# Second attention: the gate products of the interleaved mix first, four of its units in the first two rounds

### Which function is being tuned?

```python
def hybrid_mixer(h, w_in, fox_f_bias, fox_qk_g, dsa_qk_g, w_br_fox, w_br_dsa, w_out, rope_a, rope_i, top_k):
    z = h @ w_in
    (fq, fk, fv, ff, dq, dk, dv, iq, ik, iw, ga, gb) = jnp.split(z, split_points, axis=-1)
    ...
    ya = fox_attention(fq, fk, fv, log_f).reshape(B, S, FOX_WIDTH)       # 8 heads of 64, causal, with forget gates
    ...
    yb = dsa_attention(dq, dk, dv, iq, ik, iw, top_k).reshape(B, S, DSA_WIDTH)
    merged = jax.nn.sigmoid(ga) * (ya @ w_br_fox) + jax.nn.sigmoid(gb) * (yb @ w_br_dsa)
    return merged @ w_out

# dsa_attention, for one block of 128 queries: an index score picks the top_k = 128 keys of each query
dots = jnp.einsum('bqhd,bkd->bqhk', iqb, ik) * idx_scale
score = jnp.einsum('bqh,bqhk->bqk', iwb, jax.nn.relu(dots))
score = jnp.where(admissible[None], score, -jnp.inf)
_, sel = lax.top_k(score, top_k)
```

### What does the change do?

All eight gate slabs of `mixa2` come first, in the order of blocks 0, 3, 2, 1, and the four projections behind them. The first two slabs (block 0, four units, 16 quarters) are multiplied in rounds 0 and 1, in banks 3 and 4, which the turns use from round 2 on; the first two turns wait for the gates' tanh, which frees these banks. The gates of blocks 1 to 3 are kept in `part2`, where the results will stand, and `gsig3` goes. `FILL2` and `SELECTED` are spread anew; units in a round, before: none in rounds 0 to 4, then 1, 1, 1, 1, 2, 2, 2, 3, 3, 3, 3, 2, 0; after: 2, 2, 0, 0, 0, 2, 2, 2, 2, 2, 2, 1, 2, 1, 1, 1, 1, 1. ScalarE does a round's filling but its last unit ahead of the copy in the middle of the round, and VectorE leaves a round's last unit to the next round.

```diff
@@ -176,7 +176,6 @@
         dkT = t4("dkT", 40, 1)
         dvrow = sb("dvrow", [P, NT, 64], F32, R + 42 * KB)
         iqT = t4("iqT", 46, 2)
-        gsig3 = t4("gsig3", 46, 2)
         ikT = t4("ikT", 50, 1)
         sel = t4("sel", 52, 4, F32R)
         selx = t4("selx", 52)
@@ -363,24 +362,31 @@
         UNITS2 += [("dsa", i, cc) for i in range(NT) for cc in range(2)]
         BLOCKS2 = [i + 1 for _, i, _ in UNITS2]
         TURNS2 = [sum(BLOCKS2[:u]) for u in range(len(UNITS2) + 1)]
-        FILL2 = [0] * 6 + [1, 2, 3, 4, 6, 8, 10, 13, 16, 19, 22, 24, 24]
+        FILL2 = [0, 2, 4, 4, 4, 4, 6, 8, 10, 12, 14, 16, 17, 19, 20, 21, 22, 23, 24]
         N_SELECT = 2 + 2 * (TOPK // 8)
-        SELECTED = [0, 0, 4, 12, 20, 27, 34, 40, 46, 57, 68, 78, 88, 96, 102, 102, 102, 102, 102]
+        SELECTED = [0, 0, 0, 4, 8, 10, 23, 36, 49, 59, 70, 79, 87, 95, 102, 102, 102, 102, 102]
         at_qk, at_max, at_exp, at_nrm, at_tr, at_pt, at_pv, at_hi, at_done = (
             {ph: sem(f"{ph}_{w}") for ph in ("nsa", "fd")} for w in ("qk", "max", "exp", "nrm", "tr", "pt", "pv", "hi", "done"))
         mb_g, mb_p, mb_sig, mb_m = (sem(n) for n in ("mb_g", "mb_p", "mb_sig", "mb_m"))
         ma_g, ma_p, ma_sig, ma_m, ma_t, ma_hi = (sem(n) for n in ("ma_g", "ma_p", "ma_sig", "ma_m", "ma_t", "ma_hi"))
         masks_ready = sem("masks_ready")
-        BRANCH = [(0, 0), (0, 1), (1, 0), (1, 1), (0, 2), (1, 2), (2, 0), (2, 1), (2, 2), (3, 0), (3, 1), (3, 2)]
+        BLOCK_ORDER = {"mixb1": (0, 1, 2, 3), "mixa2": (0, 3, 2, 1)}
+        BRANCH = {"mixb1": [(0, 0), (0, 1), (1, 0), (1, 1), (0, 2), (1, 2), (2, 0), (2, 1), (2, 2), (3, 0), (3, 1), (3, 2)],
+                  "mixa2": [(n, q) for n in BLOCK_ORDER["mixa2"] for q in (0, 1)] + [(n, 2) for n in BLOCK_ORDER["mixa2"]]}
 
         def branch_done(done, name, n, c, step):
 
-            return (done, n + (5 if name[-1] == "2" else 1)) if c == 0 else (w_used, AT[name] + BRANCH.index((n, step)) + 1)
+            if c == 0:
+                return done, BLOCK_ORDER[name].index(n) + (5 if name[-1] == "2" else 1)
+            return w_used, AT[name] + BRANCH[name].index((n, step)) + 1
+
+        def branch_bank(name, n, c, step):
+            return 3 + c if name == "mixa2" and n == 0 and step < 2 else 6 + c
 
         def branch_gate(name, n, c):
             if name == "mixb1":
                 return (gsig2 if n == 1 else gsig)[:, c, :]
-            return (gsig3 if n == 1 else gsig2)[:, c, :]
+            return gsig2[:, c, :] if n == 0 else part2[2 * n + c]
 
         MOD_UP0 = [1] * 8 + [0] * 8
         MOD_UP1 = [0] * 4 + [1] * 8 + [0] * 4
@@ -502,7 +508,7 @@
 
                 s = AT[name]
                 if name in ("mixb1", "mixa2"):
-                    for n, step in BRANCH:
+                    for n, step in BRANCH[name]:
                         load_next(s, cols(w, 4 * step, gate + 256 * n, P) if step < 2 else cols(wp, 0, 256 * n, P))
                         s += 1
                     return
@@ -859,26 +865,34 @@
 
             def branch(name, d, k0, k1, outs, outs_ready):
 
-                (n, step), c = BRANCH[d // 2], d % 2
-                s, before = AT[name] + d // 2, 8 if name[-1] == "2" else 0
+                (n, step), c = BRANCH[name][d // 2], d % 2
+                s, before, x = AT[name] + d // 2, 8 if name[-1] == "2" else 0, BLOCK_ORDER[name].index(n)
                 if k0 == 0:
                     if c == 0:
                         pe.wait_ge(w_split, s + 1)
-                    if d < 2 and name == "mixa2":
-                        pe.wait_ge(ix_relu, len(UNITS))
+                    if name == "mixa2":
+                        if step == 0 and x == 1:
+                            pe.wait_ge(ix_relu, len(UNITS))
+                        elif step == 0 and x > 1:
+                            pe.wait_ge(mb_sig, before + 2 * (x - 1) + c + 1)
+                        elif step == 2 and x == 0:
+                            pe.wait_ge(mb_sig, before + 6 + c + 1)
+                            pe.wait_ge(*outs_ready)
+                        elif step == 2:
+                            pe.wait_ge(mb_m, before + 2 * (x - 1) + c + 1)
                     elif (n, step) in ((1, 0), (0, 2)):
                         pe.wait_ge(mb_sig, before + (1 if step == 0 else 3) + c)
                     elif step == 0 and n >= 2 or (n, step) == (1, 2):
                         pe.wait_ge(mb_m, before + 2 * (n - 1) + c + 1)
                     elif step == 2:
                         pe.wait_ge(mb_sig, before + 2 * n + c + 1)
-                    if (n, step) == (0, 2):
+                    if name == "mixb1" and (n, step) == (0, 2):
                         pe.wait_ge(*outs_ready)
                 hi, lo = slab(s)
                 rhi, rlo = (hhi, hlo) if step < 2 else outs
                 for k in range(k0, k1):
                     kk = 4 * step + k if step < 2 else k
-                    mm = three(ps[:, 6 + c, :], hi[:, k, P * c:P * c + P], lo[:, k, P * c:P * c + P],
+                    mm = three(ps[:, branch_bank(name, n, c, step), :], hi[:, k, P * c:P * c + P], lo[:, k, P * c:P * c + P],
                                rhi[:, kk, :], rlo[:, kk, :], kk == 0, kk == (7 if step < 2 else 3))
                 if k1 == 4 and k1 > k0:
                     if c == 1:
@@ -1024,6 +1038,8 @@
                         pe.wait_ge(at_nrm["fd"], u + 1)
                     if t >= 2:
                         pe.wait_ge(at_pt["fd"], t - 1)
+                    else:
+                        pe.wait_ge(mb_sig, 8 + t + 1)
                     for p in range(2):
                         for g in range(2):
                             mm = pe.transpose(ps[:, 3 + t % 2, (2 * g + p) * P:(2 * g + p + 1) * P],
@@ -1062,12 +1078,17 @@
                         index_unit(2 * r)
                     if r < n:
                         score_pair(r, 0)
+                    if r < 2:
+                        filler(r, 0, quarters // 2)
                     for j in range(nb + 1):
                         if j == (nb + 1) // 2:
                             if 2 * r + 1 < len(UNITS):
                                 index_unit(2 * r + 1)
                             if r < n:
                                 score_pair(r, 1)
+                        if r < 2:
+                            filler(r, quarters // 2, quarters)
+                            continue
                         if j < nb:
                             turn(r - 2, j)
                         filler(r, quarters * j // (nb + 1), quarters * (j + 1) // (nb + 1))
@@ -1501,7 +1522,7 @@
                     if r < n:
                         if r % 2:
                             high(AT["mixb1"] + r // 2 + SLOTS)
-                        (m, step), c = BRANCH[r // 2], r % 2
+                        (m, step), c = BRANCH["mixb1"][r // 2], r % 2
                         if step == 1:
                             sc.wait_ge(*branch_done(mb_g, "mixb1", m, c, 1))
                             if m >= 2:
@@ -1557,20 +1578,20 @@
                         sc.wait_ge(ix_acc, SUMS[u - 1])
                     sc.activation(rel[u % 2][:, :, 0:w], ps[:, 6:8, 0:w], ACT.Relu, scale=32 ** -0.5).then_inc(ix_relu, 1)
 
-                def filled(r):
-                    for d in range(FILL2[r], FILL2[r + 1]):
-                        (n, step), c = BRANCH[d // 2], d % 2
+                def filled(units):
+                    for d in units:
+                        (n, step), c = BRANCH["mixa2"][d // 2], d % 2
                         if c == 1:
                             high(AT["mixa2"] + d // 2 + SLOTS)
                         if step == 1:
                             sc.wait_ge(*branch_done(mb_g, "mixa2", n, c, 1))
-                            if n >= 2:
-                                sc.wait_ge(mb_m, 8 + (1 if n == 2 else 5) + c)
-                            sc.activation(branch_gate("mixa2", n, c), ps[:, 6 + c, :], ACT.Tanh, scale=0.5).then_inc(mb_sig, 1)
+                            sc.activation(branch_gate("mixa2", n, c), ps[:, branch_bank("mixa2", n, c, 1), :], ACT.Tanh,
+                                          scale=0.5).then_inc(mb_sig, 1)
 
                 n = len(UNITS2)
                 for r in range(n + 2):
                     nb = BLOCKS2[r - 2] if r >= 2 else 0
+                    units = range(FILL2[r], FILL2[r + 1])
                     if r >= 4 and r % 2 == 0:
                         outputs(r // 2 - 2)
                     if 2 * r < len(UNITS):
@@ -1583,9 +1604,10 @@
                                 index_relu(2 * r + 1)
                             if r < n:
                                 exponentials(r, 1)
+                            filled(units[:-1])
                         if j < nb:
                             copy_turned(r - 2, j)
-                    filled(r)
+                    filled(units[-1:])
                 outputs(7)
 
             def forget():
@@ -2012,7 +2034,7 @@
```

(15 more changed lines are left out.)

### What did one profiled run look like?

The page is one execution under the profiler, slowest core; times in us unless marked ns, Lnnn a source line. Parts: engine busy times, 40 slices in busy tenths (PEclk is TensorE's granted clock), DMA queues, the critical chain, the costliest instruction groups (busy, mean ns, idle before and its releaser), DMA issues.

```text
span 2088.4 us, 25917 instructions
## 1 busy us (share of the span) xinstructions
PE 2011.7 (96%) x9460; PEld 1577.6 (76%) x9460; DVE 927.1 (44%) x1500; ACT 730.9 (35%) x1213; POOL 789.8 (38%) x333
## 2 busy tenths in 40 slices
PE   7999899999999999998899999998889999999999
PEld 5778555588888888887788888774556888888887
DVE  5753655433632443556662105676972432111211
ACT  5233445433432332332223224525444333222221
POOL 3365321144454345334443443230122433444442
PEclk8999999999999999999999999997999999999999
DMA  6345021134657467447543343230021433343441
GB/s 165 91 114 139 21 51 41 35 91 111 181 131 199 124 168 201 125 130 200 158 103 81 100 111 71 51 81 21 22 60 42 107 95 81 95 104 83 101 100 61
DMA packets 156614, 211.16 MB, mean 101 GB/s; under 512 B 15432, under 2 KB 133736, under 8 KB 156392
## 3 DMA queue, kind: packets, MB, share of 16 engines
q1 hardware_dynamic: 140672, 166.37, 32.0%
q10 hardware_dynamic: 15848, 43.51, 7.0%
HBM read 206.69 MB, written 2.10 MB: 100 GB/s over the span
## 4 chain that ended last, share of the span: by engine, by line
PE 48%; issue 32%; POOL 13%; DVE 5%; ACT 1%; ACTq 0%; POOLq 0%; DVEq 0%
PE ps L595 15%; PE ps L597 14%; PE ps L596 14%; POOL wlo L559 12%; DVE top L2180 1%; DVE score L2182 1%; PE ps L1008 1%; DVE ps L2074 1%; PE ps L1029 0%; PE ps L1049 0%; PE ps L856 0%; PE ps L762 0%; PE ps L638 0%; PE ps L1044 0%; DVE score L2165 0%
## 5 line engine op out<-in xcount | busy, mean ns | idle before, releaser
L559 POOL TENSOR_TENSOR wlo<-raw,whi 128x1024 fp32r<-128x1024 f32 (+1 forms) x317 | 774.4, 2460 | 1239.1 <-ACT whi L1294 1210.3
L595 PE MATMUL ps<-hhi,whi 128*128 128x512 f32 x1488 | 595.6, 400 | 16.1 <-POOL wlo L559 12.1
L597 PE MATMUL ps<-hhi,wlo 128*128 128x512 f32 x1488 | 583.2, 392 | 0.0
L596 PE MATMUL ps<-hlo,whi 128*128 128x512 f32 x1488 | 582.7, 392 | 0.0
L1294 ACT ACTIVATE whi<-raw 128x1024 fp32r<-128x1024 f32 x309 | 316.3, 1053 | 392.1 <-PE ps L597 364.8
L595 PEld LDWEIGHTS ps<-hhi,whi 128*128 128x128 f32 x1488 | 281.7, 189 | 88.2 <-issue 18.9
L597 PEld LDWEIGHTS ps<-hhi,wlo 128*128 128x128 f32 x1488 | 281.3, 189 | 60.0
L596 PEld LDWEIGHTS ps<-hlo,whi 128*128 128x128 f32 x1488 | 281.9, 189 | 56.2 <-issue 1.4
L595 PE MATMUL ps<-hidhi,whi 128*128 (+1 forms) x608 | 236.6, 389 | 0.0
L597 PE MATMUL ps<-hidhi,wlo 128*128 (+1 forms) x608 | 236.5, 389 | 0.0
L596 PE MATMUL ps<-hidlo,whi 128*128 (+1 forms) x608 | 236.5, 389 | 0.0
(11 more groups left out here) (374 smaller groups left out, 2447.7 us busy)
## 6 DMA issues: line engine op xcount, KB each, us to landing
raw<-in_ffn_w SPq DMA_DIRECT2D x264, 256.0 KB, 3.8
raw<-in_w_in SPq DMA_DIRECT2D x154, 256.0 KB, 3.9
trig<-in_ada_w ACTq DMA_DIRECT2D x72, 512.0 KB, 4.6
raw<-in_w_up SPq DMA_DIRECT2D x64, 256.0 KB, 3.9
raw<-in_w_down SPq DMA_DIRECT2D x64, 256.0 KB, 4.0
raw<-in_w_out SPq DMA_DIRECT2D x32, 256.0 KB, 3.9
xrow<-in_x ACTq DMA_DIRECT2D x4, 512.0 KB, 6.5
raw<-in_cmp_k_w SPq DMA_DIRECT2D x8, 256.0 KB, 3.8
```

The lines of the kernel that those rows point to most:

```text
L559: last = pool.tensor_tensor(lo, src, hi.bitcast(F32), ALU.subtract)
L595: pe.matmul(out_, lhi, rhi, start=first, stop=False)
L596: pe.matmul(out_, lhi, rlo, start=False, stop=False)
L597: return pe.matmul(out_, llo, rhi, start=False, stop=last)
```

### How fast was the old version?

| what | value |
|---|---|
| three runs | 2087.36, 2091.97, 2284.46 us; median 2091.97 |
| the profiled execution, and its span | 2090.18 us, 2088.4 us |
| busy, share of the span | PE 96%, weight loads 76%, VectorE 44%, ScalarE 35%, GpSimd 38% |
| first index product and last value product of the second attention | 1413.5 us, 1601.1 us |
| 1413 to 1602 us, of 189 us | PE 170.24, VectorE 134.70, ScalarE 88.60, GpSimd 33.33; granted clock 0.92 |

### What did the forecast say?

The prediction saw three limits in the second attention: low clock with waits in front, VectorE in the middle, TensorE at the end. Gains 14 - 2 + 3 = 15 us from about 2090 gave 2075 us, range 2063 to 2087.

### Faster or slower?

The edit hardly moved the run time (-0.27%).

The changed kernel takes 2081.8 us (14 runs, 2080.03 to 2084.44), the kernel before 2087.26 us (14 runs, the three above among them; the slow one of 2284.46 us does not count in the ratio). The ratio is 0.9973 with a 95% interval of 0.9965 to 0.9980. The profiled execution of the changed kernel is the slowest of its 14 runs, 2084.44 us; its span is 2082.5 us.

A forecast was written before the change was run, and what follows sets the result against it.

The forecast's parts named there:

- The last rounds: Second attention, rounds 12 to 17: TensorE sets the path; seven units of filling fewer are 18.7 us, about 14 kept as gain.
- The middle: Second attention, rounds 5 to 11: three more units (8 us) go mostly into TensorE's gaps, costing about 2 us.
- The rival: Selection held back in rounds 2 to 4, packed behind, stretches VectorE's limit; bunched filling delays scores: about 2098 us; no separate chance.
- The front: Second attention, rounds 0 and 1: 10.7 us of dense products keep the clock at its upper level, gaining 3 us.

### Why the direction was right and the size was not

The forecast was 2075 us, a gain of 15: 14 from the last rounds, 3 from a faster clock in rounds 0 and 1, less 2 for more filling in the middle. Measured were 2081.8 us against 2087.3, a gain of 5.5. The gain comes from the last rounds, 12 to 17, which have seven units of filling instead of fourteen: they are 12.9 us shorter in the profiles. The main cause of what is missing: the attention's rounds 5 to 7 grew from 23.8 to 32.2 us. Two things were added there, three units of filling on TensorE and 20 steps of the selection on VectorE (39 instead of 19, as fewer were done earlier: the late selection), and either alone makes these rounds last 30.2 or 30.9 us, as the engine that it fills is then full. Rounds 8 to 11 gave 1.9 of the 8.4 us back, so that the middle cost 6.5 us where 2 were forecast. Nearly as much is missing in front: by the same two profiles rounds 0 to 4 cost 1.2 us where a gain of 3 was forecast.

- **The last rounds: right.** From round 12 to the last output the forecast was to keep 14 of the 18.7 us of filling taken out. Measured: 67.6 us before, 54.7 after, a gain of 12.9. It does flatten: with ten units instead of fourteen there the stretch took 57.4 to 58.6 us, 9.0 to 10.2 less or 2.3 to 2.6 a unit; the step from ten units to seven, with the late selection in both kernels, gave 2.7 more (57.4 to 54.7), 0.9 a unit.
- **The middle: the step that failed.** The forecast was that "three more units (8 us) go mostly into TensorE's gaps, and cost about 2". The gaps had been read in one window, 1520 to 1540 us, where TensorE was busy 15.71 of 20 us. That is rounds 10 to 12. Of the units that moved, one went into each of rounds 5 to 8, and in rounds 5 to 7 TensorE was already busy 21.73 of 23.8 us. With the old selection and two units a round these three rounds took 30.2 us, TensorE busy through all 30.2: each added unit cost 6.4 / 3 = 2.1 us of its 2.7. The rounds that did have gaps, 8 to 11, got no more filling over all (seven units before and after).
- **The rival was half right.** The way named to the other side was selection packed 13 steps to a round behind rounds 2 to 4, with VectorE's limit stretching over the rest, and a time of 2098 us. The stretching came true in the same three rounds: late selection alone, put into the kernel before, stretched them from 23.8 to 30.9 us with VectorE busy 29.42. It did not eat the whole gain, because the two limits lie side by side instead of adding (32.2 us with both), and because VectorE was done, at 1560 us instead of 1540, before the end of the rounds that had lost filling.
- **What the delay of selection bought: less than it cost.** Three pairs of kernels differ in the selection alone. With the late one, rounds 2 to 4 were 0.2, 2.2 and 2.6 us shorter, at clocks that differ as well (0.90 to 1.00 there with the late one, 0.86 to 0.95 with the old one), and rounds 5 to 7 were 2.0, 7.1 and 7.1 us longer; 1.1 to 1.3 us came back in rounds 8 to 11.
- **The front: the price was left out.** The forecast was that dense products keep the clock up in rounds 0 and 1, for a gain of 3 us. The clock there did rise, from 0.59 to 0.95, and the first 64x512 scores fell from 1083 to 662 ns. But TensorE had been busy 17.59 of the 19.1 us of these rounds, and the four units bring 48 products, 10.7 us at the 0.223 us each of the stage behind the attention. Now TensorE is busy all of 22.2 us; with 1.9 us given back in rounds 2 to 4 the front cost 1.2 us.
- **The low clock in front was that of one execution.** The kernel before with late selection alone has no products of the branch in rounds 0 and 1 either, and its profile shows a clock of 0.96 there: 14.7 us, TensorE busy 10.89. Add the 10.7 us, and it is 21.6; the four kernels with the early units took 21.3 to 22.3 us. Against that profile, which has the selection of the changed kernel, rounds 0 to 4 cost 8.2 us (54.9 against 46.7), not 1.2. What the four units cost in front in the median run is open.
- **What paid for the change is the four units moved from the end to the front.** A kernel with only them and the new order of slabs (selection and the middle's filling put back) took 2081.21 us, ratio 0.9973 (0.9963 to 0.9984), the same as the whole change (0.9965 to 0.9980). The rest of the new spread shows no gain: against that kernel the changed one gains 3.9 us in the last rounds, 0.8 before round 5 and 0.7 in rounds 8 to 11, and loses 8.4 in rounds 5 to 7, 3.0 us lost by the two profiles; by the medians it is 0.6 us, which the intervals do not tell from none.

The Trainium skill, "Perfetto Trace Analysis", section "Optimization Strategy", says that the most-contended engine can change over a kernel's regimes, and that gaps are looked for within the regime of interest. This case agrees on both: VectorE was the fuller engine in rounds 8 to 11 of the kernel before (38.85 of 40.4 us) and TensorE from round 12 on (64.81 of 67.6), and by the window of rounds 10 to 12 TensorE was free 4.29 of 20 us, which would be 5.1 us in rounds 5 to 7, and it was free 2.1 us there, of 23.8.

### What carries over to other kernels?

Before work is moved into "gaps", measure the gaps of the very rounds that receive it, on every engine that gets more to do; a window a few rounds later says nothing about them. When two engines are both near their limit, undoing one of two changes shows little: a pair of changes wants all four combinations. A clock read in one profile is that of one execution; before a gain is counted on it, a second profile should show it too. Work whose inputs are ready early can be taken out of a late stage where its engine is full; here four units moved so, with the new order of slabs, were worth all 6 us that any of these kernels gained. Work of another engine should not be pushed later to make early rounds lighter before it is known that the later rounds have room on that engine.

### What was not expected of the hardware?

The length of a round with few products varies with the clock that an execution happens to be granted. Round 0 has the same instructions on all engines in the kernel before and in the one with only the late selection. Its windows in the two profiles, in this order:

```profile
1416.70:1426.60 9.90, 9.90 (x25) 3.70 (x24) 4.52 (x12) 4.95 (x11) 1.32 (x1) 0.50 0.45 106
```

```profile
1415.50:1422.00 6.50, 5.92 (x25) 2.37 (x24) 4.55 (x13) 3.81 (x9) 0.98 (x1) 0.94 0.66 161
```

The same 25 matmuls took 9.9 us at a clock of 0.50 and 6.5 us at 0.94. So the low clock read ahead of the prediction was that of one execution, and the gain counted on it need not be there in others. With the early units, the four profiles show 0.95 to 1.00 over rounds 0 and 1, and 21.3 to 22.3 us; without them it is 0.59 in one and 0.96 in the other. So the early units are not shown to be needed for the high clock, and whether they make it more frequent would take more profiles. The Trainium skill, "TensorE: Matmul & The Clock Gate", section "What's actually happening", says that activity of TensorE releases the throttle, and that the moment of release varies from run to run. On the varying moment these traces agree: the same round ran at 0.50 in one execution and at 0.94 in another, and in the first of them TensorE was busy all 9.9 us of it without a rise of the clock.
